# The last four input tiles of a gated linear attention layer, computed with features on the partitions by seven block products each

### Which function is being tuned?

```python
def gla_branch(h, w_in, w_gate_up, gate_bias, out_norm_w):
    q, k, v, r, z, xq = split_cols(h @ w_in, [512, 512, 2048, 16, 3072, 1024])
    ...
    o = gla_chunked(...)
    o = rms_norm_2(o, out_norm_w).reshape(b_, l_, SEQ_WIDTH)
    return o.astype(h.dtype), z, xq

# in second_block
        xa = memory_attention(xq, mem_n, xa_w_kv[i])       # 4 heads of 256, 256 memory tokens
        y = jnp.concatenate([seq_out.astype(x.dtype), xa.astype(x.dtype)], axis=-1) * jax.nn.silu(z)
        x = x + y @ w_out[i]
```

### What does the change do?

The last four tiles are computed by a new class, `FeatureTiles`, whose products are those of `TokenTiles` with the operands swapped: the weights are the stationary side, the 128 tokens of a row block the moving side, and each product is two blocks of features. GpSimd makes their weight sums, ScalarE and VectorE their combinations; SiLU is a pass of its own on ScalarE. xq goes to the buffer of q and k, and the weight sums of late tiles and output tiles take turns in two sets of buffers, one of them new (`late_sums`). The first product of output tile 0 stands ahead of the scores, and the first of output tile 1 ahead of the transposes of the attention weights. `Strassen`, `TokenTiles` and `OutProjection` themselves are unchanged.

```diff
--- before.py
+++ after.py
@@ -1828,6 +1828,24 @@
         dve.drain()
 
 
+class FeatureTiles(TokenTiles):
+
+
+
+    def ps(self, bank, h):
+        return super().ps(bank, h).rearrange("p (f t) -> p f t", f=2)
+
+    def pe_products(self, pe, i, bank, products, start):
+        factors = self.factors(i, self.rows_of(), self.row_sums)
+        for h, p in enumerate(products):
+            rows, w = factors[p]
+            for f in range(2):
+                for kk in range(4):
+                    last = pe.matmul(self.ps(bank, h)[:, f, :], w[:, kk, f * P:(f + 1) * P], rows[:, kk, :],
+                                     start=(start and h == 0 and f == 0 and kk == 0), stop=(kk == 3), skip_group_check=True)
+        return last
+
+
 class OutProjection(Strassen):
 
 
@@ -1975,9 +1993,10 @@
                                for i in range(flat(x).shape[1] // (4 * n))]
         small = pieces(qT[:], P) + pieces(kT[:], P) + pieces(endT[:].rearrange("p h t s -> p (h t) s"), P)
         small += [k.row("gla_bias").rearrange("p (k n) -> p k n", k=4)] + pieces(xqT[:], P)
-        large = pieces(state[:], TOK) + pieces(eq[:], TOK) + pieces(qk[:], TOK) + pieces(ek[:], TOK)
+        late_sums = sb("late_sums", [P, 3, 1024])
+        large = pieces(state[:], TOK) + pieces(eq[:], TOK) + pieces(late_sums[:], TOK)
         out = OutProjection(k, "gla", T_GLA_OUT, zT, (0, 4), (small[0:3], small[3:6], small[6:9]), (large[0:3], large[3:6]),
-                            ctx, sq=junk)
+                            ctx, fresh=0, sq=junk)
         z_tm = [qk[:, :, 0:512], qk[:, :, 512:1024], ek[:]]
         z_tm.append(kT[:].rearrange("p h t -> p (h t)").rearrange("p (t n) -> p t n", t=TT))
         tm = [qk[:, :, m * 512:(m + 1) * 512] for m in range(2)] + [v[:, :, m * 512:(m + 1) * 512] for m in range(4)] + z_tm
@@ -1985,12 +2004,19 @@
                            [[zT[:, 4 * (3 * b + j):4 * (3 * b + j) + 4, :] for j in range(3)] for b in range(2)],
                            lambda i: [tm[i][:, t, TOK * h:TOK * h + TOK] for t in range(TT) for h in range(2)],
                            (junk[:, 0:TOK], junk[:, TOK:], out.part[:]))
-        names = ("low_rank_in", "gla_half_done", "z_silu_done", "half_out_dve", "half_out_act", "r_done", "rT_ready", "g_pre", "g_abs_ready",
+        xq = qk[:].rearrange("p t n -> p (t n)").rearrange("p (f t) -> p f t", f=8)
+        late_dst = [None] + [zT[:, 16 + 4 * m:20 + 4 * m, :] for m in range(2)] + [xq[:, 4 * m:4 * m + 4, :] for m in range(2)]
+        halves = lambda x: x.rearrange("p (f t) -> p f t", f=2)
+        late = FeatureTiles(k, "gla_fm", T_GLA + 9, k.hT, tiles.row_sums, (large[3:6], large[0:3]),
+                            lambda i: [late_dst[i][:, 2 * h:2 * h + 2, t * P:(t + 1) * P] for t in range(TT) for h in range(2)],
+                            (halves(junk[:, 0:TOK]), halves(junk[:, TOK:]), halves(out.part[:])))
+        late.rows_ready = tiles.rows_ready
+        names = ("low_rank_in", "gla_half_done", "z_silu_done", "half_out_dve", "r_done", "rT_ready", "g_pre", "g_abs_ready",
                  "g_log_ready", "g_ready", "cum_done", "decay_exp_done", "decayed", "gla_turned", "gla_qkT_ready", "att_done",
                  "att_ready", "state_update_done", "state_ready", "o_tile_out", "o_ready", "o_copied", "o_summed",
                  "o_rstd_ready", "o_gated", "o_turned", "gla_z_ready", "xa0_scored", "xa0_max_ready", "xa0_exp_done",
                  "xa0_p_ready", "xa0_turned", "xa0_pT_ready", "xa0_out_done")
-        (low_in, half_done, z_silu, out_dve, out_act, r_done, rT_ready, g_pre, abs_ready, log_ready, g_ready, cum_done, exp_done,
+        (low_in, half_done, z_silu, out_dve, r_done, rT_ready, g_pre, abs_ready, log_ready, g_ready, cum_done, exp_done,
          dec_ready, turned, qkT_ready, att_done, att_ready, upd_done, state_ready, tile_out, o_ready, o_copied, summed,
          rstd_ready, gated, o_turned, z_ready, scored, max_ready, xa_exp_done, p_ready, p_turned, pT_ready,
          xa_out) = (k.sem(n) for n in names)
@@ -2006,21 +2032,13 @@
         hT_ps = lo.rearrange("p (t b) (f c) -> p t b f c", t=TT, f=4)
 
 
-        dsts = {10 + m: zT[:, 16 + 4 * m:20 + 4 * m, :] for m in range(2)} | {12 + m: xqT[:, 4 * m:4 * m + 4, :] for m in range(2)}
-        FM, TM_END, Z_HALVES, HALVES = 20, 10, range(20, 24), 28
-
-        def half_bank(i):
-            bank = k.ps[:, 6 + i % 2, :]
-            return bank if i < 2 else bank.rearrange("p (f t) -> p f t", f=2)
-
-        def half_dst(i):
-            return tm[0][:, i, :] if i < 2 else dsts[i // 2][:, 2 * (i % 2):2 * (i % 2) + 2, :]
+        TM_END, N_LATE = 10, 4
 
         def wait_half(engine, i):
             if i % 2:
-                engine.wait_ge(k.tile_done, T_GLA + i // 2 + 1)
+                engine.wait_ge(k.tile_done, T_GLA + 1)
             else:
-                engine.wait_ge(half_done, 1 if i == 0 else 2 + (i - FM) // 2)
+                engine.wait_ge(half_done, 1)
 
         rows_of = lambda c: slice(64 * c, 64 * c + 64)
         state_ps = lambda h: two((4, 0, 2, 4)[h])
@@ -2053,24 +2071,13 @@
 
             @block.tensor
             def _(pe):
-                def half(i):
-                    m, h = T_GLA + i // 2, i % 2
+                def half(h):
                     if h == 0:
-                        k.wait_tile(pe, m)
-                    if i >= FM + 2:
-                        pe.wait_ge(out_act, i - FM - 1)
-                    elif i >= FM:
-                        pe.wait_ge(tiles.rest_out if h else tiles.c11_out, TM_END - 1)
-                    w, bank = k.slot(m), half_bank(i)
-                    if i < 2:
-                        for kk in range(KD):
-                            last = pe.matmul(bank, k.hT[:, kk, h * P:(h + 1) * P], w[:, kk, :],
-                                             start=(kk == 0), stop=(kk == KD - 1))
-                    else:
-                        for f in range(2):
-                            for kk in range(KD):
-                                last = pe.matmul(bank[:, f, :], w[:, kk, (2 * h + f) * P:(2 * h + f + 1) * P],
-                                                 k.hT[:, kk, :], start=(kk == 0), stop=(kk == KD - 1))
+                        k.wait_tile(pe, T_GLA)
+                    w, bank = k.slot(T_GLA), k.ps[:, 6 + h, :]
+                    for kk in range(KD):
+                        last = pe.matmul(bank, k.hT[:, kk, h * P:(h + 1) * P], w[:, kk, :],
+                                         start=(kk == 0), stop=(kk == KD - 1))
                     last.then_inc(k.tile_done if h else half_done, 1)
 
                 def intra(t):
@@ -2167,24 +2174,32 @@
                 for i in range(7, TM_END):
                     tiles.pe_first(pe, i)
                     tiles.pe_second(pe, i)
-                half(20)
-                half(21)
+                pe.wait_ge(tiles.c11_out, TM_END - 1)
+                pe.wait_ge(tiles.rest_out, TM_END - 1)
+                late.pe_first(pe, 1)
+                late.pe_second(pe, 1)
                 for r in range(2):
                     pe.wait_ge(gated, r + 1)
                     if r:
                         pe.wait_ge(z_ready, 1)
                     turn(k, pe, v[:, :, r * 1024:(r + 1) * 1024], KD, fm(lo), o_turned)
-                    half(22 + r)
-                for i in range(24, HALVES):
-                    half(i)
-                pe.wait_ge(out_act, HALVES - FM)
+                    if r == 0:
+                        late.pe_first(pe, 2)
+                late.pe_second(pe, 2)
+                for i in range(3, N_LATE + 1):
+                    late.pe_first(pe, i)
+                    late.pe_second(pe, i)
+                out.pe_tile(pe, 0, out.PRODUCTS[:1])
+                pe.wait_ge(late.c11_out, N_LATE)
+                pe.wait_ge(late.rest_out, N_LATE)
                 for h in range(4):
                     for t in range(TT):
                         for c in range(2):
-                            last = pe.matmul(s_ps[:, 2 * h + t, :], xqT[:, 2 * h + c, t * P:(t + 1) * P],
+                            last = pe.matmul(s_ps[:, 2 * h + t, :], xq[:, 2 * h + c, t * P:(t + 1) * P],
                                              kmT[:, 2 * h + c, :], start=(c == 0), stop=(c == 1))
                 last.then_inc(scored, 1)
-                out.pe_tile(pe, 0)
+                out.pe_tile(pe, 0, out.PRODUCTS[1:])
+                out.pe_tile(pe, 1, out.PRODUCTS[:1])
                 pe.wait_ge(p_ready, 1)
                 for h in range(4):
                     for m in range(2):
@@ -2192,14 +2207,14 @@
                             last = pe.transpose(t_ps[:, h, m, t * P:(t + 1) * P], p[:, 2 * h + t, m * P:(m + 1) * P],
                                                 k.c("ident"))
                 last.then_inc(p_turned, 1)
-                out.pe_tile(pe, 1, out.PRODUCTS[:2])
+                out.pe_tile(pe, 1, out.PRODUCTS[1:3])
                 pe.wait_ge(pT_ready, 1)
```

(57 more changed lines are left out.)

### Where does the old version spend its time?

One profiled execution on the slowest core, in us unless ns is written; L12 is line 12 of the kernel. 1 busy time (PEld: TensorE's weight loads), 2 busy tenths in 40 slices (PEclk: granted clock), 3 DMA queues, 4 the chain that ended last, 5 costly groups with the idle time before them and its releaser, 6 DMA issues. The chain is left out here.

```text
span 1472.2 us, 24368 instructions
## 1 busy us (share of the span) xinstructions
PE 1362.4 (93%) x10107; PEld 1024.5 (70%) x10107; DVE 652.9 (44%) x1236; ACT 264.1 (18%) x573; POOL 228.5 (16%) x227
## 2 busy tenths in 40 slices
PE   5999999998788986978899999999999999999998
PEld 2476546665556653645478688888887877788887
DVE  2545542100100110101624336384399999986563
ACT  2313121110100110101120031100333333320000
POOL 0000100000000000000547530298121221000000
PEclk9999999999989997999999999999999999999999
DMA  9855769999999999999634343466653444334440
GB/s 399 325 229 216 303 268 407 425 425 427 424 426 426 426 425 424 425 428 410 241 119 167 115 154 132 155 216 227 221 191 135 152 146 152 130 128 158 170 169 34
DMA packets 50827, 388.22 MB, mean 264 GB/s; under 512 B 6288, under 2 KB 21392, under 8 KB 29088
## 3 DMA queue, kind: packets, MB, share of 16 engines
q1 hardware_dynamic: 48128, 381.35, 65.0%
q10 hardware_dynamic: 2592, 5.31, 1.0%
HBM read 379.76 MB, written 6.88 MB: 263 GB/s over the span
## 5 line engine op out<-in xcount | busy, mean ns | idle before, releaser
L1490 DVE TENSOR_TENSOR ada_part<-ada_part,ps 64x256 f32<-64x256 f32 x32 | 13.5, 423 | 417.6 <-ACT ada_part L1445 417.6
L2589 PE MATMUL ps<-hT,ring 128*128 128x256 f32 x768 | 170.6, 382 | 1.0 <-PEq L2029 1.0
L2589 PEld LDWEIGHTS ps<-hT,ring 128*128 128x128 f32 x768 | 146.2, 192 | 20.5 <-issue 1.4
L1558 POOL TENSOR_SCALAR end_stat<-end_ss 128x1 f32<-128x1 f32 x2 | 0.9, 472 | 491.7 <-ACT expert L1548 491.6
L1358 PE MATMUL ps<-memT,hT 128*128 128x256 f32 x192 | 50.9, 425 | 21.0 <-DMA hT<-in_mem_quarters 20.3
L1445 ACT ACTIVATE ada_part<-ps 64x256 f32<-64x256 f32 x32 | 12.1, 377 | 323.7 <-PE ps L1395 323.7
L267 PE MATMUL ps<-ring,hT 128*128 128x512 f32 x160 | 69.8, 594 | 0.0
L1061 PEld LDWEIGHTS ps<-sel,tokens 128*128 128x128 f32 x544 | 62.0, 192 | 8.1 <-issue 8.1
L1878 PE MATMUL ps<-ring,zT 128*128 128x256 f32 x288 | 66.9, 380 | 0.0
L1061 PE MATMUL ps<-sel,tokens 128*128 128x64 f32 x544 | 64.3, 277 | 0.7 <-DVE sel L1070 0.7
L1358 PEld LDWEIGHTS ps<-memT,hT 128*128 128x128 f32 x192 | 40.2, 215 | 29.5 <-DMA hT<-in_mem_quarters 22.1
(11 more groups left out here) (653 smaller groups left out, 2533.7 us busy)
## 6 DMA issues: line engine op xcount, KB each, us to landing
ring<-in_weights SPq DMA_DIRECT2D x69, 2048.0 KB, 7.9
expert<-in_experts SPq DMA_DIRECT2D x36, 2048.0 KB, 24.1
ring<-in_experts SPq DMA_DIRECT2D x35, 2048.0 KB, 23.6
expert_room<-in_experts SPq DMA_DIRECT2D x12, 2048.0 KB, 23.4
late_room<-in_experts SPq DMA_DIRECT2D x12, 2048.0 KB, 25.6
hT<-in_mem_quarters SPq DMA_DIRECT2D x20, 512.0 KB, 23.8
s_c_bar<-c_bar_out ACTq DMA_DIRECT2D x16, 256.0 KB, 2.7
c_bar<-s_c_bar SPq DMA_DIRECT2D x16, 256.0 KB, 2.7
```

The source lines that it names most:

```text
L1490: dve.tensor_tensor(act_s, gate, h_ps[w3_out, :], ALU.mult).then_inc(act_ready, 1)
L2589: last = pe.matmul(out[:, f, :], w[:, kk, (2 * h + f) * P:(2 * h + f + 1) * P], k.hT[:, kk, :], start=(kk == 0), stop=(kk == KD - 1))
```

### What were the times without the change?

| | before |
|---|---|
| median of 3 runs | 1475.91 us (1473.51 to 1476.65) |
| profiled execution, its own time | 1474.02 us |
| profiled execution, span | 1472.2 us |
| TensorE matmul busy | 1362.4 us (93%) |
| TensorE weight load busy | 1024.5 us (70%) |
| VectorE busy | 652.9 us (44%) |
| ScalarE busy | 264.1 us (18%) |
| GpSimd busy | 228.5 us (16%) |
| the plain late tiles (L2072), matmul busy | 55.7 us, 256 records |
| mean granted TensorE clock | 0.973 |

### What did the forecast say?

TensorE's work per late tile was taken to set the pace. Saving 5.0 us in the tiles plus 0.7 us of covered wait, less 0.3 us for small gaps, made 5.4 us: 1470.5 us, range 1467.5 to 1474.0.

### Faster or slower?

New time over old: 1.0138, so slower.

The kernel became slower: 1497.18 us against 1476.28 us, a ratio of 1.0138 with a 95% interval of 1.0117 to 1.0159, some 20 us more (medians of four runs each). The forecast was 1470.5 us. The profile after is of the fastest of its four runs, 1493.76 us.

What follows compares the result with a forecast made beforehand.

Steps and rivals of the forecast that it cites:

- the new work lies beside that path: Late tiles: GpSimd's sums, about 9.7 us a tile against TensorE's 12.6, and VectorE's small pieces stay off TensorE's critical path.
- small gaps: TensorE's late-tile stretch: an allowance of 0.3 us for short idle times, taken off the expected saving.
- The pace of 128-column matmuls: TensorE, late tiles: 448 records of 128 columns take 49 to 51.4 us, likeliest 50.3.
- the rival: TensorE, late tiles: unhidden weight loads, 0.19 us a pair, 85 us in all, 30 us more, 1506 us; slower given 0.06.
- The saving inside the late tiles: TensorE, four last input tiles: from about 55.3 us before to likeliest 50.3 after, 5.0 us saved.
- The place that the forecast called the tightest: VectorE's copy of the turned output, behind a sum of late tile 2, should end within half a microsecond of its need.
- what follows the scores would shift whole: After the changed stretch: later weight loads wait for finished tiles, so the following work moves by the full saving, 5.4 us.

### Why was the prediction wrong?

**The main cause.** The weight sums of the new late tiles run on GpSimd, 2.36 us an operation, and beside them a VectorE instruction with both inputs in SBUF takes up to the length of a whole GpSimd operation. VectorE's four products with the output gain took 10.46 us instead of 2.73, its row sums 2.2 to 2.8 us instead of 0.69, one product of 64 columns 2.38 us instead of 0.22. VectorE's list runs in order, and the steps that TensorE waits for stand behind these. Taking GpSimd's sums away from the changed kernel, with VectorE's list untouched and raw weight blocks multiplied in place of the sums, brought it from 1497.2 us (against 1476.3 before) to 1472.8 us (against 1476.7), ratio 0.998 (0.9968 to 0.9993); adding the same sums to the kernel before, with its plain tiles, brought that to 1491.5 us, ratio 1.0097 (1.0076 to 1.0119).

**The step that failed: "the new work lies beside that path".** The forecast held that the new work of GpSimd and VectorE costs TensorE next to nothing, and gave back 0.3 us for small gaps; 17.0 us of idle time were measured. It checked GpSimd's work for whether it would be ready in time, at 9.7 us a tile against 12.6 us of TensorE's, and it was in time, though the sum of late tile 2 took 11.1 us. It took VectorE's pieces at the length that they had with GpSimd at rest. In this stretch of the kernel before GpSimd was at rest from 866 to 948 us, so none of the rows read there could show the two engines together. The rows that could show them stood elsewhere in the same profile: at 722 us the row sums took 2.67 to 2.85 us each beside GpSimd's sums, at 897 us 0.69. The forecast did not draw on them.

**How 20 us come together.** From input tile 9's last product to the scores the stretch grew from 61.3 to 81.0 us, by 19.7. The idle time in it grew from 0.7 to 17.0 us (6.92 + 5.32 + 0.17 + 4.56), by 16.3. The strings behind the gaps lost 6.4 us: 32 records took 6.48 instead of 3.57 us after the first, the sixteen transposes 3.41 instead of 1.75 after the second, 16 records about 1.8 us more after the third. One product of the output projection was pulled into the stretch, 1.7 us that belonged to the part behind it before. The late tiles themselves saved 55.3 - 50.0 = 5.3 us. That makes 16.3 + 6.4 + 1.7 - 5.3 = 19.1; 0.6 us are not assigned.

**The three gaps.** The first: the products with the gain stand ahead of the last combination of input tile 9, and the first late tile needs that combination's bank. Leaving out only the weight sum of late tile 2, which ran beside them, took that gap from 6.92 to 0.89 us and left the other two. Its size also hangs on a wait of the change: the first late tile waits for both banks ahead of its first product, though its first 32 records go to the one that ScalarE had freed. In the kernel before, with the same sums added, the first half waited for that bank alone, and the combination, as late as here, cost 0.17 us. The second: the coefficient work of the next layer, some dozen instructions of 0.2 us with two SBUF inputs, was caught by the sum of late tile 3 (four of them took 1.36, 2.38, 2.19 and 1.74 us), and the copy of the turned output, which frees the banks for the second turn, came late. The third: the row sums of the output projection were caught by the sum of late tile 4, and stood ahead of late tile 3's combination. These two causes are read from the times in the profile; neither sum was left out alone.

**The clock.** In the stretches behind the three gaps (6.4, 3.4 and 3.7 us long) the granted clock read 0.55, 0.50 and 0.57, which is 1.2 of the 2.4 GHz for most of each stretch, after TensorE had been idle for 6.9, 5.3 and 4.6 us; in the stretches of work behind these it read 1.00. The idle 0.69 us of the kernel before and the 0.89 us of the runs without the sums brought no such stretch. The forecast had no term for this, as it had no gap. The Trainium skill, "TensorE: Matmul & The Clock Gate", section "HAM oscillation — how this bites in real kernels", describes waits between bursts of matmuls, there for a DMA, with a return to the slower clock after each; the trace agrees, here with waits for VectorE and 6.4 us lost in three places.

**The contention, and how far it is shown.** With memsets of GpSimd in the place of its sums, writing and not reading, the products with the gain took 2.73 us beside them and the kernel 1470.3 us (one run). The row sums kept their 0.69 us there too. The memsets are shorter than the sums, 0.95 against 2.36 us, and another kind of instruction, so the part of the reading rests on one comparison. VectorE instructions with one of their two inputs in PSUM kept their 0.42 us beside the sums, before and after. GpSimd suffers too: its operations went from 2.36 to 2.6 to 2.8 us, and to 3.2 us beside VectorE's 1024-column products in the kernel before with the sums added. The Trainium skill, "SBUF — State Buffer", section "Who interferes with whom", says that a VectorE instruction with two SBUF inputs contends with a GpSimd instruction that reads SBUF, not with one that only writes it. The same page of the Trainium skill, section "SBUF: two separate sides", adds that the one that starts first holds the shared ports for its whole instruction and the other blocks. The runs agree: VectorE's instructions came out one or a few for each GpSimd operation, and one of the four products with the gain took 2.6 us on average, about the length of such an operation.

**What was right.** The pace of 128-column matmuls was forecast at 0.112 us a record (50.3 us in all) and measured at 0.112; the rival, weight loads that do not hide behind so short a matmul, did not occur. The saving inside the late tiles, forecast at 5.0 us, was 5.3. Without the sums the stretch from the first late product to the scores, counted without the product pulled in and with the 0.89 us gap ahead of it, took 54.6 us against 59.6 before: 5.0 us net, where the forecast said 5.4. The whole time fell by less, 3.9 us between the medians. The place that the forecast called the tightest, the copy of the turned output, came in time without the sums, and TensorE had no gap at it; with them it is the second gap, of 5.32 us. That what follows the scores would shift whole held to about 1 us: it took 534.6 us before and 534.0 after, where the product of 1.7 us that now stands ahead of the scores would have left 532.9. The forecast range ended at 1474.0 us, because its downside held only small stalls, and the strongest contrary case named was the wrong one: it asked whether TensorE's new shape would cost more, not what GpSimd's new work would do to VectorE.

**What stays open.** The two parts do not add up: the sums alone cost about 14.8 us and the new tiles alone gain about 3.9, but together they cost 20.9, so some 10 us come only where both meet. The timelines give the reason for part of this, since the new tiles put more of VectorE's combinations on TensorE's path (the first gap was 0.17 us with plain tiles and 6.92 with the new ones, the third did not exist with plain tiles); its split in microseconds was not measured. Nor was it tried to let the first late tile wait for the second bank only ahead of the product that needs it; its first 32 records take 3.6 us at full pace, so by an estimate about that much of the first gap would go. Whether the late tiles gain with their sums on VectorE, or on GpSimd at times when VectorE reads PSUM, was not tried.

### What carries over to other kernels?

Before giving an idle GpSimd elementwise work that reads SBUF, list the VectorE instructions that will run beside it and mark those with both inputs in SBUF: each can grow to the length of a GpSimd operation, here from 0.2 us to 2.4, or from 0.7 to 2.8. Then ask which step of the critical engine stands behind them in VectorE's list. A profile in which the two engines never meet in the stretch of interest cannot price this; look in the same trace for a place where they do meet, and compare one instruction at both.

A gap of several microseconds on TensorE can cost more than itself: here the half-paced matmuls behind three gaps of 16.8 us in all cost 6.4 us more.

### What did the runs show of the hardware that was not expected?

- VectorE instructions with two SBUF inputs, 128x512: 0.69 us alone, 2.67 to 2.85 us beside GpSimd's subtractions of 128x1024, and 0.69 us beside its memsets. With one input in PSUM: 0.42 us beside either.
- A small instruction was held nearly as long as a large one: 128x64 took up to 2.38 us instead of 0.22, 128x512 2.6 us on average instead of 0.69.
- f32 matmuls of 128 moving columns, each with a weight load of its own, keep 0.112 us a record, against 0.216 us for 256 columns: half the columns cost 52% of the time.
- GpSimd's subtraction of 128x1024 lengthens too: 2.36 us alone, 2.6 to 2.8 us beside VectorE's instructions of 512 columns, up to 3.28 us beside those of 1024.
